# Reordering the units of a hybrid mixer layer, with more warm-up products and a two-part rounding of x

**Profiler page.** One profiled execution on the slowest core, in us unless ns is written; L12 is line 12 of the kernel. 1 busy time (PEld: TensorE's weight loads), 2 busy tenths in 40 slices (PEclk: granted clock), 3 DMA queues, 4 the chain that ended last, 5 costly groups with the idle time before them and its releaser, 6 DMA issues.

```text
span 150.7 us, 2685 instructions; the slowest of 8 cores (149.1 to 150.7 us)
## 1 busy us (share of the span) xinstructions
PE 142.2 (94%) x940; PEld 128.1 (85%) x940; DVE 125.3 (83%) x302; ACT 99.1 (66%) x232; POOL 1.3 (1%) x6
## 2 busy tenths in 40 slices
PE   6989999999999999999999999999999999999920
PEld 2568899988888999989999999999999987888920
DVE  1348548699899999958998889999988799999983
ACT  3356555699943887899965365978999979900110
POOL 3000000000000000000000000000000000000000
PEclk9999999999999999999999999999999999999995
DMA  4999999864002608850278037999533925400033
GB/s 82 185 379 302 299 340 285 252 159 166 2 2 63 220 4 257 269 179 4 53 234 241 35 57 210 234 278 324 155 114 124 377 85 148 137 0 0 0 141 139
DMA packets 8690, 24.63 MB, mean 163 GB/s; under 512 B 1376, under 2 KB 1888, under 8 KB 8672
## 3 DMA queue, kind: packets, MB, share of 16 engines
q1 hardware_dynamic: 8240, 23.74, 51.4%
q10 hardware_dynamic: 432, 0.68, 2.0%
HBM read 23.36 MB, written 1.05 MB: 162 GB/s over the span
## 4 chain that ended last, share of the span: by engine, by line
PE 89%; DMA 5%; DVE 2%; issue 1%; DVEq 0%; ACT 0%; SPq 0%
PE bank L576 35%; PE bank L609 15%; PE bank L506 11%; PE bank L598 8%; DMA raw<-w 5%; PE bank L531 4%; PE bank L738 3%; PE bank L733 2%; PE bank L593 2%; PE bank L763 1%; PE bank L764 1%; PE bank L657 1%; PE bank L643 1%; PE bank L680 1%; PE bank L702 1%; PE bank L760 1%
## 5 line engine op out<-in xcount | busy, mean ns | idle before, releaser
L576 PE MATMUL bank<-xt_hi,w_hi 128*128 128x256 f32 (+2 forms) x144 | 42.8, 297 | 0.0
L576 PE MATMUL bank<-xt_hi,w_lo 128*128 128x256 f32 (+2 forms) x144 | 40.9, 284 | 0.0
L576 PE MATMUL bank<-xt_lo,w_hi 128*128 128x256 f32 (+2 forms) x144 | 40.9, 284 | 0.0
L848 ACT ACTIVATE w_hi<-raw 128x1024 fp32r<-128x1024 f32 x27 | 28.5, 1060 | 14.7 <-DMA raw<-w 5.0
L1090 DVE TENSOR_TENSOR w_lo<-raw,w_hi 128x1024 fp32r<-128x1024 f32 x27 | 32.6, 1220 | 4.7 <-ACT w_hi L848 4.3
L576 PEld LDWEIGHTS bank<-xt_hi,w_hi 128*128 128x128 f32 x144 | 27.1, 188 | 0.5 <-issue 0.2
L576 PEld LDWEIGHTS bank<-xt_lo,w_hi 128*128 128x128 f32 x144 | 27.2, 189 | 0.0
L576 PEld LDWEIGHTS bank<-xt_hi,w_lo 128*128 128x128 f32 x144 | 27.2, 189 | 0.0
L1101 DVE TENSOR_TENSOR w_lo<-raw,w_hi 128x512 fp32r<-128x512 f32 (+1 forms) x7 | 4.3, 614 | 7.2 <-ACT w_hi L853 7.1
L1054 ACT ACTIVATE rstd<-mv,eps 128x1 f32<-128x1 f32 x2 | 0.6, 294 | 12.8 <-DVE mv L1476 12.8
L506 PE MATMUL bank<-xt_hi,w_hi 128*128 128x440 f32 x32 | 8.7, 368 | 0.0
(11 more groups left out here) (185 smaller groups left out, 320.1 us busy)
## 6 DMA issues: line engine op xcount, KB each, us to landing
raw<-w SPq DMA_DIRECT2D x31, 512.0 KB, 5.1
raw<-w SPq DMA_DIRECT2D x6, 256.0 KB, 8.8
prep<-xr SPq DMA_DIRECT2D x2, 512.0 KB, 7.0
out<-prep SPq DMA_DIRECT2D x4, 256.0 KB, 2.1
landing<-xt SPq DMA_DIRECT2D x2, 440.0 KB, 11.7
kc<-consts SPq DMA_DIRECT2D x1, 751.0 KB, 10.9
landing<-xt ACTq DMA_DIRECT2D x3, 220.0 KB, 8.1
prob<-b_out SPq DMA_DIRECT2D x2, 256.0 KB, 7.2
```

The costliest lines, as they stand in the source:

```text
L576: mm = nc.tensor.matmul(o, wx[:, c], xx[:, kt, toks], start=(kt == 0 and step == 0), stop=(kt == KT - 1 and step == 2))
L848: nc.scalar.activation(w_parts(n)[0], raw[n % RAWS][:], ACT.Copy).then_inc(sem["w_hi"], 1)
```

**Starting point.**

- three timed runs: 152.72, 170.05, 170.07 us
- profiled execution: 152.51 us
- its span, slowest core (eight cores): 150.7 us (149.1 to 150.7)
- mean granted TensorE clock of the cores: 0.985 to 0.994
- TensorE matmul busy: 142.2 us, 94%
- VectorE / ScalarE busy: 125.3 us (83%) / 99.1 us (66%)
- bytes read from HBM: 23.36 MB

**Computes.**

```python
h = jnp.einsum('bsd,de->bse', x, w_in[l]) + b_in[l]
qa, fa, ia, ub, qc, kc, vc, z = _split_columns(h)
o_a = hgrn2_mixer(qa, fa, ia, lower_bounds[l], a_norm_gain[l])
o_b = pool_mixer(ub, pool_w[l], pool_scale[l])
o_c = swa_sink_mixer(qc, kc, vc, attn_sinks[l])
mix = jnp.concatenate([o_a, o_b, o_c], axis=-1) * jax.nn.silu(z.astype(jnp.float32))
y = jnp.einsum('bse,ed->bsd', mix.astype(dtype), w_out[l]) + b_out[l]
x = layer_norm(ALPHA * x + y, ln_gain[l], ln_bias[l]).astype(dtype)
# hgrn2: S_t = diag(f_t) S_{t-1} + (1 - f_t) outer i_t,  o_t = S_t^T q_t,
#        f = lb + (1 - lb) * sigmoid(forget logits)
# x: (1, 2048, 1024) float32
```

**Patch.** The units come in the order F0 I0 F1 I1 F2 F3 I2 I3, and CK 0 and Q 0 stand ahead of B 0. F 2 and F 3 are now multiplied together, head by head (last_forget). Since I 1 is used sooner, the first 64 columns of x (x_ends) are rounded in two parts. 20 warm-up products are done instead of 13. The step lists of the three engines are rearranged to fit. (The lists of ScalarE and VectorE, not shown past their beginnings, follow the same order.)

```diff
-UNITS = [("F", 0), ("I", 0), ("F", 1), ("F", 2), ("F", 3), ("I", 1), ("I", 2), ("I", 3)]
-UNITS += [("CQ", 0), ("CQ", 1), ("B", 0), ("CK", 0), ("Q", 0), ("G", 0), ("CV", 0), ("Q", 1), ("B", 1)]
+UNITS = [("F", 0), ("I", 0), ("F", 1), ("I", 1), ("F", 2), ("F", 3), ("I", 2), ("I", 3)]
+UNITS += [("CQ", 0), ("CQ", 1), ("CK", 0), ("Q", 0), ("B", 0), ("G", 0), ("CV", 0), ("Q", 1), ("B", 1)]
...
+END_PARTS = (slice(0, 2), slice(2, 6))
-WARM_UP = 13
+WARM_UP = 20
...
     "pe": """
-        forget_logits 2; forget_logits 3; unit I 1 0; unit I 1 1; unit I 2 0; unit I 2 1; unit I 3 0; unit I 3 1; turn 0;
-        unit CQ 0 0; turn 1; reach_turn; unit CQ 0 1; turn 2; unit CQ 1 0; turn 3; unit CQ 1 1; near_state; branch;
+        unit I 1 0; unit I 1 1; last_forget 0; last_forget 1; last_forget 2; last_forget 3; unit I 2 0; unit I 2 1;
+        unit I 3 0; unit I 3 1; turn 0; unit CQ 0 0; unit CQ 0 1; unit CQ 1 0; unit CQ 1 1; turn 1; unit CK 0 0;
+        reach_turn; unit CK 0 1; turn 2; unit Q 0 0; turn 3; unit Q 0 1; near_state; branch; logits 0; unit B 0 0;
...
     "act": """
-        split_high 5; ends_high; split_high 6; split_high 7; take_forget 0; forget 0; take_forget 1; take_forget 2;
+        split_high 6; ends_high 1; split_high 7; take_forget 0; forget 0; take_forget 1; log 0; forget 1; take_forget 2;
...
     "dve": """
-        ends_low; split_low 5; split_low 6; take_forget 0; split_low 7; forget 0; take_forget 1; take_forget 2; scan 0;
+        split_low 6; ends_low 1; take_forget 0; split_low 7; forget 0; take_forget 1; scan 0; forget 1; take_forget 2;
...
-            load(AT["F", 2])
+            load(AT["I", 1])
...
-            for n in range(AT["F", 3], LOADS_BEFORE_BRANCH):
+            for n in range(AT["F", 2], LOADS_BEFORE_BRANCH):
...
+            def last_forget(h):
+
+                for p in (2, 3):
+                    if h == 0:
+                        pe.wait_ge(sem["w_lo"], lows(AT["F", p]) + 1)
+                        pe.wait_ge(sem["x_lo"], p - FIRST_PAIRS + 1)
+                    for j in range(2):
+                        for step in range(3):
+                            mm = forget_product(p, h, j, step)
+                    if h == A_HEADS - 1:
+                        mm.then_inc(sem["unit_done"], 1)
+                if h < A_HEADS - 1:
+                    mm.then_inc(sem["f_logits"], 1)
...
-                                pe.wait_ge(sem["ends_low"], 1)
+                                pe.wait_ge(sem["ends_low"], 1 if p == 1 else 2)
...
+            split_high(AT["I", 1])
+            ends_high(0)
...
+            split_low(AT["I", 1])
+            ends_low(0)
```

More of the change, by code:

```diff
@@ L211 @@
         first_forget 0 0; first_values 0; first_forget 0 1; first_values 1; first_forget 1 0; first_forget 1 1;
-        forget_logits 2; forget_logits 3; unit I 1 0; unit I 1 1; unit I 2 0; unit I 2 1; unit I 3 0; unit I 3 1; turn 0;
-        unit CQ 0 0; turn 1; reach_turn; unit CQ 0 1; turn 2; unit CQ 1 0; turn 3; unit CQ 1 1; near_state; branch;
-        unit B 0 0; unit B 0 1; unit CK 0 0; unit CK 0 1; unit Q 0 0; logits 0; unit Q 0 1; logits 1; unit G 0 0;
-        unit G 0 1; unit CV 0 0; unit CV 0 1; unit Q 1 0; v_turn; unit Q 1 1; p_turn 0; unit B 1 0; pool_mix 0;
@@ L216 @@
[L216 to L220, removed]
@@ L221 @@
-        unit G 6 1; unit O 0 0; unit O 0 1; norm 2; unit O 1 0; norm 3; unit O 1 1; unit O 2 0; unit O 2 1; unit O 3 0;
-        unit O 3 1; unit O 4 1; unit O 5 1; unit O 6 1; unit O 7 1""",
-    "act": """
-        split_high 5; ends_high; split_high 6; split_high 7; take_forget 0; forget 0; take_forget 1; take_forget 2;
[L225 to L236, removed]
@@ L237 @@
-    "dve": """
-        ends_low; split_low 5; split_low 6; take_forget 0; split_low 7; forget 0; take_forget 1; take_forget 2; scan 0;
[L239 to L254, removed]
@@ new lines @@
+        unit I 1 0; unit I 1 1; last_forget 0; last_forget 1; last_forget 2; last_forget 3; unit I 2 0; unit I 2 1;
+        unit I 3 0; unit I 3 1; turn 0; unit CQ 0 0; unit CQ 0 1; unit CQ 1 0; unit CQ 1 1; turn 1; unit CK 0 0;
+        reach_turn; unit CK 0 1; turn 2; unit Q 0 0; turn 3; unit Q 0 1; near_state; branch; logits 0; unit B 0 0;
+        unit B 0 1; logits 1; unit G 0 0; unit G 0 1; unit CV 0 0; unit CV 0 1; unit Q 1 0; unit Q 1 1; v_turn; p_turn 0;
+        chunk_scores 0 0; unit B 1 0; chunk_scores 0 1; p_turn 1; attend 0; unit B 1 1; attend 1; unit Q 2 0;
@@ new lines @@
+        chunk_out 0 0; unit Q 2 1; chunk_scores 1 0; chunk_scores 1 1; chunk_out 0 1; unit G 7 0; pool_mix 0; unit G 7 1;
+        unit Q 3 0; unit Q 3 1; chunk_out 1 0; unit G 2 0; chunk_out 1 1; unit G 2 1; unit G 1 0; unit G 1 1; pool_mix 1;
+        chunk_scores 2 0; chunk_scores 2 1; unit G 5 0; norm 0; unit G 5 1; unit G 4 0; chunk_out 2 0; norm 1;
+        unit G 4 1; unit G 3 0; chunk_out 2 1; chunk_scores 3 0; unit G 3 1; chunk_scores 3 1; unit G 6 0; unit G 6 1;
+        chunk_out 3 0; unit O 0 0; chunk_out 3 1; norm 2; unit O 0 1; unit O 1 0; norm 3; unit O 1 1; unit O 2 0;
@@ new lines @@
+        unit O 2 1; unit O 3 0; unit O 3 1; unit O 4 1; unit O 5 1; unit O 6 1; unit O 7 1""",
+    "act": """
+        split_high 6; ends_high 1; split_high 7; take_forget 0; forget 0; take_forget 1; log 0; forget 1; take_forget 2;
+        split_high 8; take_forget 3; log 1; forget 2; split_high 9; log 2; end_exp 0; split_high 10; exponentials 0 0;
+        end_exp 1; mean_weights; forget 3; log 3; end_exp 2; turn 0; take CQ 0; exponentials 0 1; split_high 11;
+        split_high 12; split_high 13; turn 1; take CQ 1; end_exp 3; turn 2; turn 3; take CK 0; take Q 0; near_state;
+        branch; split_high 14; exp_table 0; take B 0; logits 0; split_high 15; exponentials 1 0; take G 0;
+        exponentials 1 1; split_high 16; take CV 0; logits 1; split_high 17; split_high 18; take Q 1; split_high 19;
+        p_turn 0; v_turn; p_turn 1; attend 0; attend 1; split_high 20; take B 1; take Q 2; mix 0; split_high 21;
+        exponentials 2 0; chunk_out 0 0; exponentials 2 1; pool_mix 0; chunk_out 0 1; take G 7; split_high 22;
+        split_high 23; chunk_out 1 0; take Q 3; chunk_out 1 1; take G 2; split_high 24; exponentials 3 0; ln_table 0;
+        exponentials 3 1; split_high 25; pool_mix 1; take G 1; norm 0; take G 5; split_high 26; sigmoid 7; norm 1;
+        sigmoid 8; take G 4; split_high 27; mix 1; chunk_out 2 0; chunk_out 2 1; take G 3; sigmoid 9; mix 2; sigmoid 10;
+        split_high 28; take G 6; mix 3; chunk_out 3 0; split_high 29; sigmoid 11; chunk_out 3 1; norm 2; mix 4; mix 5;
+        norm 3; mix 6; mix 7; split_high 30; split_high 31; split_high 32; split_high 33; spread 0; spread 1""",
@@ new lines @@
+    "dve": """
+        split_low 6; ends_low 1; take_forget 0; split_low 7; forget 0; take_forget 1; scan 0; forget 1; take_forget 2;
+        split_low 8; end_sums 0; differences 0; forget 2; scan 1; end_sums 1; take_forget 3; end_keys 0; split_low 9;
+        split_low 10; end_keys 1; scan 2; end_sums 2; forget 3; take_values 0; take_values 1; take_values 2; scan 3;
+        reach 0; end_keys 2; split_low 11; end_sums 3; reach 1; split_low 12; end_keys 3; key_products 0; take_values 3;
+        split_low 13; branch; differences 1; use_sigmoid 0; logits 0; query_products 0; split_low 14; windows 0;
+        normalise 0; split_low 15; logits 1; split_low 16; use_sigmoid 1; normalise 1; split_low 17; key_products 1;
+        use_sigmoid 2; split_low 18; chunk_scores 0; split_low 19; query_products 1; mix 0; split_low 20;
+        advance_state 0; windows 1; differences 2; use_sigmoid 3; chunk_scores 1; key_products 2; query_products 2;
+        use_sigmoid 4; advance_state 1; split_squares 0; mix_low 0; split_low 21; use_sigmoid 5; split_low 22;
+        differences 3; use_sigmoid 6; split_low 23; split_low 24; chunk_scores 2; key_products 3; split_low 25;
+        split_squares 1; start_sigmoid 7; start_sigmoid 8; query_products 3; advance_state 2; use_sigmoid 7;
+        split_low 26; scale 0; mix 1; scale 1; mix 2; use_sigmoid 8; split_low 27; split_squares 2; start_sigmoid 9;
+        mix_low 1; start_sigmoid 10; chunk_scores 3; use_sigmoid 9; use_sigmoid 10; mix_low 2; mix 3; mix 4;
+        start_sigmoid 11; advance_state 3; mix_low 3; split_low 28; mix 5; split_low 29; split_squares 3; use_sigmoid 11;
+        scale 2; mix_low 4; mix 6; mix_low 5; scale 3; mix_low 6; mix 7; residual 0; mix_low 7; split_low 30;
+        split_low 31; residual 1; split_low 32; split_low 33; take_half 0 0; take_half 0 1; take_half 1 0; moments 0;
+        finish 0; take_last 0; take_last 1; moments 1; finish 1""",
@@ L392, in lows, with ends_of @@
             return n - FIRST_UNITS
+        def ends_of(part):
+            tiles = slice(END_PARTS[part].start + 2, END_PARTS[part].stop + 2)
+            return landing[:, 0:KT * WIN].rearrange("p (k t) -> p k t", k=KT)[:, tiles, 0:EDGE]
         own = slice(NEAR, WIN)
@@ L803, in far_path @@
```

(15 more changed lines are left out.)

**Estimate beforehand.** TensorE was taken to bound the kernel; seven more warm-up products add 1.6 us on core 4 and 0.9 on core 6, lifting the slowest core from 150.7 to about 151.8 and the time from 152.6 to 153.6 us (range 152.4 to 155.4).

**Effect.** Change in run time: +0.66%.

The changed kernel took 154.05 us in the median of 13 executions (153.5 to 171.74). Against the kernel before on the same chip the ratio is 1.0066, with a 95% interval of 1.0045 to 1.0087: 1.0 us slower, within 2%.

What follows compares the result with a forecast made beforehand.

Steps and rivals of the forecast that it cites:

- the order of the units: On TensorE, busy almost end to end: a new order gives back next to nothing and can only add waits, expected few.
- a start for each core plus a constant: Start of the values: seven products add 1.6 us on core 4; core 6 absorbs 0.7 and adds 0.9 us.
- The size of a product: Warm-up on TensorE: 512 columns cost about 0.23 us at the later pace, an estimate, so 1.6 us for seven more.
- The crowding ahead of the branch: Forget logits ready about 5 us later crowd VectorE and ScalarE ahead of the branch, costing TensorE one to three microseconds.
- The way to a faster kernel: I 1 between forget units removes hidden TensorE stalls, longer warm-up keeps the clock up everywhere; time ends at 151.9 us.

**Why the prediction came near in size, and which step was wrong.**

**Main cause.** The kernel is 1.0 us slower (ratio 1.0066, interval 1.0045 to 1.0087) because seven more warm-up products stand ahead of the first real one on TensorE, which is then busy to its last product. "The values" below are the first products of the block I 0 (L531 before, L539 after), and "the stretch" is the time from there to the start of TensorE's last product. The values start at 10.16 us on the mean of eight cores instead of 9.15. With the products put back to 13 and all else changed, the start was 9.15 again and the time 0.9966 (0.9925 to 1.0006) of before; with 20 products in the old order the start was 10.24, a core's mean span rose by 0.85 us, and the time was 1.0033 (1.0000 to 1.0065). The traces show the later start both ways. The runs of these two experiments were on another chip than the first measurement. By the last ratio the seven products alone cost 0.5 us there, with an interval from 0 to 1.0; why it is less than the shift of the start is said below.

**The step that failed: the order of the units was put at nothing.** The forecast was 153.6 us, up 1.0 from 152.6, all of it from the warm-up; the order was to give back next to nothing and to add few waits. The median was 154.05 us, and the three usable executions of before, 152.72 to 153.09 us, put the measured step at 1.0. But the order did both: it removed a wait of up to 0.7 us on three cores and added one of 0.6 us on all eight. On the mean core the stretch grew by 0.35 us, from 133.80 to 134.15, a third on top of the 1.0 us of the start. Between the slowest core of before and that of after the two cancel (134.15 and 134.13 us), so that the sum came near its size is in part luck.

**What was removed.** In the old order VectorE waited for rows of x in its first residual step (1.1 us on core 0), and TensorE lost 0.3 to 0.7 us behind it near the last norms, on three of eight cores, among them the two slowest. The page shows no such wait on the slowest core's TensorE list; it shows only in the distance between the products of the third and the fourth norm (L770), 1.62 us on a free core and 2.10 to 2.33 on cores 6 and 0. With that step alone moved behind the mixing in the old kernel, the distance was 1.62 to 1.63 on all eight. The new lists removed it.

**What was added.** ScalarE takes the second pooling result too late, and the first norm waits 0.6 us. With that one step moved ahead of a rounding, the wait was gone on all eight cores, and the stretch fell from 134.15 to 133.3 us on five of them.

**The second failed step: a start for each core plus a constant.** The forecast added the seven products to each core's own start: 0.23 us each and 1.6 us in all, less 0.7 us of waiting on core 6, so 0.9 us there, and all 1.6 us on core 4. Measured, core 4 went from 9.48 to 10.68 us, by 1.2, and core 6 from 9.76 to 9.62, earlier than before. The size of a product was nearly right. Weight loads of the warm-up on core 7 after, the last at the lower level and the seven at the upper one:

```profile
5.98 0.15 PEld L808 LDWEIGHTS bank<-warm 128*128 128x128 bf16 x1 [0.28 <-issue]
6.41 1.41 PEld L808 LDWEIGHTS bank<-warm 128*128 128x128 bf16 x7 [0.28 <-issue]
```

They start at 6.41, 6.64 and so on to 7.72 us, 0.216 us apart: 1.5 us for seven. The Trainium skill ("TensorE: Matmul & The Clock Gate", in the part on the clock gate) gives 215.7 ns for 512 columns warm and 426.7 ns cold; the trace agrees with both, with 0.216 and 0.427 us. What failed is that a core has no start of its own. The moment at which its clock rises and the landing of its first x change from one execution to the next. By the distances of the warm-up's products the rise came between 4.2 us (core 3) and after 6.4 us (core 4) before, and between 4.6 and 6.8 us after; on core 4 before no warm-up product reached the higher pace, and the first four forget products took 1.40 us instead of the 0.87 to 1.09 of the other cores. The mean moved by 1.0 us, less than 1.5, since part was swallowed by time in which data was awaited (0.55 to 1.51 us on three cores before, 0.35 a core on average); the rest is not accounted for core by core. The slowest start of eight moved by 1.0 us as well (9.76 to 10.79), from core 6 to core 7 and not on core 4.

**The crowding ahead of the branch,** named as a risk of one to three us because the forget logits come 5 us later, did not come: after, TensorE has no wait between the warm-up and the first norm. With 13 warm-up products in the new order one core of eight waited 0.5 us at the branch's flag, and its stretch was 1.0 us longer than on most others.

**The way to a faster kernel,** that the longer warm-up keeps the clock up, is real but smaller. With 13 products, 32 of 628 core executions (kernel before, the old order with the late residual step, and the new order) had a mean clock below 0.98, and those of the kernel before on a second chip had spans of 152.2 to 154.1 us; with 20 products it was 1 of 398. On that chip 14 of 29 executions of the kernel before had such a core, and the slowest core cost 0.4 us more with 20 products instead of the mean core's 0.85. What the change costs in time thus depends on how many such cores the kernel before has on a chip: on a third chip, where there were 3 of 176, the changed kernel took 1.0051 (1.0016 to 1.0085). How large that share is on the first chip stays open: only three timed executions of before are usable there.

**What to carry to other kernels.**

In this kernel a warm-up longer than the wait for the first data delayed the start by its surplus, and one that ended ahead of the data left the clock unraised on three cores and let it fall again on a fourth: 8, 13 and 20 products gave 1.0096, 1 and 1.0033 (the first on another chip). With several cores the time is that of the worst draw, so look at the spread of starts over cores, not at one core's start plus a constant.

Where an engine is busy from end to end on the slowest core, compare the distances between fixed landmarks over all cores: cores that did the same work in 133.5 and 134.2 us had a hidden wait here, though TensorE's list of waits didn't name it. When a list of steps is made anew, check each step that frees a shared buffer against its next user.

**What the runs showed of the hardware that was not expected.**

- The moment of the first clock rise varies by over 2 us between cores that do the same: the warm-up changes from the lower to the higher pace between 4.2 and 6.8 us, and on core 4 before its products end without having changed, with work from 1.3 us on. The Trainium skill ("TensorE: Matmul & The Clock Gate", in the part on the clock gate) says that the count of cold matmuls changes from run to run; the traces agree, with 7 to 13.
- The granted clock in the rows says 1.00 ahead of that first rise, while products of 512 columns stand 0.427 us apart, the pace of 1.2 GHz. It shows a fall that comes later (0.50 on core 5 with 8 products). On cores 2, 3 and 6 with 8 products it says 1.00 while four forget products take 1.47 us, the lower pace. Ahead of the first rise, read the level from the distances.
- The length of the idle time behind 8 warm-up products did not decide the level. On core 5, whose last warm-up product already had the higher pace, 1.80 us of it were followed by a fall within 2 us of resuming; on core 4, with the higher pace too, 1.19 us were not. On cores 0, 1 and 7 the last product still had the lower pace, and the work began at the upper level after 1.18, 2.26 and 1.99 us; on cores 2, 3 and 6 it began at the lower one after 1.42, 0.88 and 0.94 us.
- The load of the rows of x that the residual step uses came 0.2 us late for VectorE on one core and 2.6 us late on another, in one and the same execution (old order, 20 products).
